# Keys, values and output projection as three products of high and low parts, in one decoder trunk

## The edit

Keys, values and output projection take `product3` as well. The memory and the mixed heads get high and low parts. All 40 weight blocks of a layer's projections go through three split stages instead of the 16 of queries and cross output through two; the third stage lies in a buffer that only the experts used. Key blocks 1 to 3 stand between the head steps, 4 to 7 behind the heads. ScalarE and VectorE split key blocks 3 to 6 within the head steps. The ring slot of a block is free once its low part is written. The second half of the values fills both of its banks together, two blocks after the scores of each of cross heads 1 and 2. The loads of the next layer's state parameters (`load_ssm`), issued by ScalarE, move behind the splits of the first projection blocks.

```diff
-FILLERS = {0: (0, 1), 1: (1, 0), 3: (1, 1), 5: (2, 0)}
+FILLERS = {0: 1, 2: 2, 4: 3}
+SPLIT_IN_HEADS = {1: 3, 3: 4, 4: 5, 6: 6}
+PAIRS = 3
+K0, OUT0, V0, Q0, V1, O0, SPLITS = 0, 8, 16, 20, 28, 32, 40
...
-        attn_jobs = [k for k in jobs if k[0] in ("q", "o")]
+        attn_jobs = [k for k in jobs if k[0] in ("kv", "out", "q", "o")]
...
         def attn_pair(m):
 
-            return w_hi[:, STAGES - 2 + m % 2, :], w_lo[:, STAGES - 2 + m % 2, :]
+            if m % PAIRS == 2:
+                return ye_lo[:, 0, :], ye_lo[:, 1, :]
+            return w_hi[:, STAGES - 2 + m % PAIRS, :], w_lo[:, STAGES - 2 + m % PAIRS, :]
...
+            def split_cols(bank_name, name, l, cb, out_cb, kq, x, x_rest):
+
+                keys = [(bank_name, l, 2 * out_cb + i) for i in range(2)]
+                banks = [claim(*k) if kq == 0 else bank(k) for k in keys]
+                w, w_rest = split_weights(name, l, cb, kq)
+                for c_ in range(4):
+                    cs_, dst = slice(c_ * P, (c_ + 1) * P), banks[c_ // 2][:, 256 * (c_ % 2):256 * (c_ % 2) + 256]
+                    for k in range(2):
+                        kk = 2 * kq + k
+                        mm = product3(dst, w[:, k, cs_], w_rest[:, k, cs_], x[:, kk, :], x_rest[:, kk, :],
+                                      kk == 0 and c_ % 2 == 0, kk == KC - 1)
...
+            def split_rows(keys, name, l, cb, kq, x, x_rest):
+
+                order = KQ.get(name, range(4))
+                first, last = kq == order[0], kq == order[-1]
+                banks = [claim(*k) if first else bank(k) for k in keys]
+                w, w_rest = split_weights(name, l, cb, kq)
+                for t in range(TT):
+                    ts = slice(t * P, (t + 1) * P)
+                    for k in range(2):
+                        kk = 2 * kq + k
+                        mm = product3(banks[t], x[:, kk, ts], x_rest[:, kk, ts], w[:, k, :], w_rest[:, k, :],
+                                      first and k == 0, last and k == 1)
...
+            def key_block(l, cb, kq):
+                split_cols("kT", "kv", l, cb, cb, kq, memT_hi, memT_lo)
+
+            def value_block(l, cb, kq):
+                split_rows([("v", l, cb, t) for t in range(TT)], "kv", l, 2 + cb, kq, memT_hi, memT_lo)
...
-                key_part(l, 0, (0,))
+                key_block(l, 0, 0)
...
                     if step in FILLERS:
-                        i, half = FILLERS[step]
-                        key_part(l, i, (half,))
+                        key_block(l, 0, FILLERS[step])
...
-                key_part(l, 3)
+                key_block(l, 1, 0)
+                key_block(l, 1, 1)
...
-                key_part(l, 2, (1,))
+                key_block(l, 1, 2)
+                key_block(l, 1, 3)
                 column_sums("ssa", "sqa_ready", sq_a, 2)
-                wait_taken(pe, "ybT", l)
-                pe.wait_ge(s["yc_T"], l + 1)
                 for cb in range(2):
-                    rows_product([("out", l, cb, t) for t in range(TT)], yT, "out", l, cb)
-                for t in range(TT):
-                    value_part(l, 0, t)
+                    for n, kq in enumerate(KQ["out"]):
+                        if cb == 0:
+                            pe.wait_ge(s["mix_lo_ready"], 4 * l + n + 1)
+                        split_rows([("out", l, cb, t) for t in range(TT)], "out", l, cb, kq, mix_hi, mix_lo)
+                for kq in range(4):
+                    value_block(l, 0, kq)
...
                     if hd in (1, 2):
-                        value_part(l, 1, hd - 1)
+                        for kq in range(2 * hd - 2, 2 * hd):
+                            value_block(l, 1, kq)
... ScalarE
+                def attn_w_hi(i):
+
+                    m = SPLITS * l + i
+                    n = job_no[attn_jobs[m]]
+                    act.wait_ge(landed[n % SLOTS], landed_at[n])
+                    if m >= PAIRS:
+
+                        before = attn_stage[m - PAIRS]
+                        if isinstance(before, int):
+                            act.wait_ge(s["attn_w_read"], before)
+                        else:
+                            wait_filled(act, *before)
+                    nc.scalar.copy(attn_pair(m)[0], slot_of(n)).then_inc(s["attn_w_hi"], 1)
...
+                for m in range(PAIRS):
+                    attn_w_hi(K0 + m)
...
+                    if step in SPLIT_IN_HEADS:
+                        attn_w_hi(SPLIT_IN_HEADS[step])
...
-                evacuate(("kT", l, 3), two(kT, 3))
+                wait_taken(act, "ybT", l)
+                mix_part(1)
+                attn_w_hi(K0 + 7)
                 wait_filled(act, "glu", l)
                 free(nc.scalar.activation(glu_s.rearrange("p c s -> p (c s)"), bank(("glu", l)), ACT.Sigmoid), "glu", l)
                 nc.scalar.preload_act_table_set(LOG_EXP)
-                if l + 1 < DEPTH:
-                    load_ssm(l + 1)
+                act.wait_ge(s["yc_T"], l + 1)
+                for kq in (2, 3):
+                    mix_part(kq)
                 act.wait_ge(s["glu_ready"], l + 1)
                 nc.scalar.activation(sq_a.rearrange("p c s -> p (c s)"), gT.rearrange("p c s -> p (c s)"),
                                      ACT.Square).then_inc(s["sqa_ready"], 1)
+                attn_w_hi(OUT0)
                 column_rstd("ssa", 256, rstd_a, "rstda")
+                attn_w_hi(OUT0 + 1)
+                act.wait_ge(s["ya_T"], l + 1)
+                mix_part(0)
+                attn_w_hi(OUT0 + 2)
+                evacuate(("kT", l, 3), two(kT, 3))
+                if l + 1 < DEPTH:
+                    load_ssm(l + 1)
+                for m in range(3, 7):
+                    attn_w_hi(OUT0 + m)
+                row_norm(h, "out", l, lambda: [attn_w_hi(m) for m in (OUT0 + 7, V0, V0 + 1, V0 + 2)])
+                for m in (V0 + 3, Q0, Q0 + 1):
+                    attn_w_hi(m)
... VectorE
-                    for i in range(4):
-                        wait_filled(dve, "normT", "mem", 0, i)
+                    transposed_lo("mem", 0, "mem_norm", 0, ("mem_hi", 0), memT_hi, memT_lo)
...
+                for m in range(PAIRS):
+                    attn_w_lo(K0 + m)
...
+                    if step in SPLIT_IN_HEADS:
+                        attn_w_lo(SPLIT_IN_HEADS[step])
...
+                mix_rest(0)
+                attn_w_lo(K0 + 7)
                 wait_taken(dve, "glu", l)
                 v.tensor_tensor(gT, gT, glu_s, ALU.mult).then_inc(s["glu_ready"], 1)
                 dve.wait_ge(s["glu_ready"], l + 1)
+                mix_rest(1)
+                mix_rest(2)
+                attn_w_lo(OUT0)
                 dve.wait_ge(s["rstda"], l + 1)
...
+                attn_w_lo(OUT0 + 1)
+                mix_rest(3)
+                attn_w_lo(OUT0 + 2)
                 key_rows(2)
-                q0, o0 = 16 * l, 16 * l + 8
+                for m in range(3, 6):
+                    attn_w_lo(OUT0 + m)
                 add_to_h([(("out", l, 0, t), t, 0) for t in range(TT)])
-                attn_w_lo(q0)
-                attn_w_lo(q0 + 1)
+                for m in (OUT0 + 6, OUT0 + 7, V0, V0 + 1):
+                    attn_w_lo(m)
                 add_to_h([(("out", l, 1, t), t, 1) for t in range(TT)])
+                attn_w_lo(V0 + 2)
                 scale_rows(h)
+                for m in (V0 + 3, Q0, Q0 + 1):
+                    attn_w_lo(m)
```

More of the change, by code:

```diff
@@ L218, in plan_banks @@
         use(2, "kT", l, 0)
+        use(1, "kT", l, 1)
         use(7, "ro", l)
@@ L228, in plan_banks @@
                 use(6 + (h - 3) // 4, "so", l, (h - 3) // 4)
[L229 to L232, removed]
+        use(0, "ybT", l)
+        turn[0] = 3
         rot("y", l)
         rot("ssc", l)
+        rot("kT", l, 2)
         rot("kT", l, 3)
@@ L248, in plan_banks @@
             rot("cs", l, h)
-            if h in (1, 2):
-                rot("v", l, 1, h - 1)
+            if h == 1:
+                rot("v", l, 1, 0)
+                rot("v", l, 1, 1)
             if h:
@@ L397, in trunk @@
         yT = sb("yT", KC, S)
+        xT_at = place()
         xT = sb("xT", KC, S)
         sb("w_lo_end", STAGES * SLOT - 2 * KC * S)
+        memT_at = place()
         memT = sb("memT", KC, S)
+        memT_hi = nc.alloc_sbuf_tensor_at("memT_hi", [P, KC, S], F32R, offset=memT_at)
         ckv_at = place()
@@ L408, in trunk @@
         y_lo = nc.alloc_sbuf_tensor_at("y_lo", [P, KC, S], F32R, offset=yT_at)
+        mix_lo = nc.alloc_sbuf_tensor_at("mix_lo", [P, KC, S], F32R, offset=xT_at)
         consts = sb("consts", CONST_W)
@@ L424, in trunk @@
         zone_s = sb("zone_s", 6144)
+        hs_hi_at = place()
         hs_hi = sb("hs_hi", TT, D, dt=F32R)
         hs_lo = nc.alloc_sbuf_tensor_at("hs_lo", [P, TT, D], F32R, offset=hs_at)
+        memT_lo = nc.alloc_sbuf_tensor_at("memT_lo", [P, KC, S], F32R, offset=hs_hi_at)
         ye_lo = sb("ye_lo", 2, D, dt=F32R)
@@ L429, in trunk @@
```

(164 more changed lines are left out.)

16 lines of the change are left out of this document (removed).

## The computation

```python
mem_n = rms_norm(mem, mem_norm_w)                       # (256, 1024), the same in both layers
for i in range(2):
    ...                                                 # S5, retention and stick-breaking groups -> y_a, y_b, y_c
    y = concat([rms_norm(y_a, gain), y_b, rms_norm(y_c, gain)])
    h = h + y @ w_out[i]                                # output projection
    q = rms_norm(h, cross_norm_w[i]) @ w_q              # cross-attention, 4 heads
    k, v = split(mem_n @ w_kv)                          # keys and values of the memory
    h = h + softmax(q k^T / 16) v @ w_o
    h = h + (swiglu(rms_norm(h)) if i == 0 else moe_swiglu(rms_norm(h)))   # dense, then top 2 of 8 experts
return rms_norm(h, final_norm_w)
```

## Where the time went without the edit

| | before |
|---|---|
| median of 3 runs | 1613.5 us (1613.49 to 1614.46) |
| the profiled execution: time, span | 1618.32 us, 1616.5 us |
| PE, DVE, ACT busy in the span | 95%, 67%, 54% |
| mean granted TensorE clock | 0.975 |
| chain that ended last: PE, DVE, ACT | 91%, 4%, 3% |

### Its profile

The page is one execution under the profiler, slowest core; times in us unless marked ns, Lnnn a source line. Parts: engine busy times, 40 slices in busy tenths (PEclk is TensorE's granted clock), DMA queues, the critical chain, the costliest instruction groups (busy, mean ns, idle before and its releaser), DMA issues.

```text
span 1616.5 us, 18715 instructions
## 1 busy us (share of the span) xinstructions
PE 1536.1 (95%) x6849; PEld 1203.1 (74%) x6849; DVE 1082.9 (67%) x1145; ACT 874.8 (54%) x1279; POOL 56.7 (4%) x70
## 2 busy tenths in 40 slices
PE   7998998899998999998889999999999999999996
PEld 6665575688886757666778888888888888888885
DVE  5946232557453844222469898888989899888995
ACT  3223333543443213332457777777777777777774
POOL 0000000067000000000000000000000000000000
PEclk9998999899999999999879999999999999999998
DMA  8431442366552351352349999899999999999991
GB/s 292 168 91 53 145 165 84 105 208 199 179 184 77 135 152 53 117 161 89 115 157 359 382 372 378 304 367 378 371 343 332 371 367 387 334 335 380 364 386 72
DMA packets 201658, 384.34 MB, mean 238 GB/s; under 512 B 20442, under 2 KB 62170, under 8 KB 201562
## 3 DMA queue, kind: packets, MB, share of 16 engines
q1 hardware_dynamic: 196982, 382.38, 67.6%
q10 hardware_dynamic: 4580, 0.71, 0.2%
HBM read 381.98 MB, written 1.05 MB: 237 GB/s over the span
## 4 chain that ended last, share of the span: by engine, by line
PE 91%; DVE 4%; ACT 3%; issue 1%; DMA 0%; SPq 0%; ACTq 0%; DVEq 0%
PE ps L809 20%; PE ps L811 20%; PE ps L810 20%; PE ps L837 8%; PE ps L851 7%; PE ps L869 3%; PE ps L930 1%; PE ps L1289 1%; PE ps L1305 1%; PE ps L1112 1%; PE ps L1095 1%; PE ps L1236 1%; DVE w_lo L1783 1%; PE ps L822 1%; PE ps L983 0%
## 5 line engine op out<-in xcount | busy, mean ns | idle before, releaser
L1783 DVE TENSOR_TENSOR w_lo<-ring,w_hi 128x2048 fp32r<-128x2048 f32 x264 | 590.1, 2286 | 47.5 <-ACT w_hi L1682 47.0
L1682 ACT CAST w_hi<-ring 128x1024 fp32r<-128x1024 f32 x528 | 513.2, 1053 | 3.2 <-PE ps L811 2.8
L809 PE MATMUL ps<-w_hi,x_hi 128*128 128x512 f32 x944 | 375.7, 398 | 4.0 <-DVE x_lo L1809 4.0
L811 PE MATMUL ps<-w_lo,x_hi 128*128 128x512 f32 x944 | 369.2, 391 | 0.0
L810 PE MATMUL ps<-w_hi,x_lo 128*128 128x512 f32 x880 | 343.8, 391 | 0.0
L809 PEld LDWEIGHTS ps<-w_hi,x_hi 128*128 128x128 f32 x944 | 178.5, 189 | 41.1 <-issue 4.8
L811 PEld LDWEIGHTS ps<-w_lo,x_hi 128*128 128x128 f32 x944 | 178.3, 189 | 38.3
L810 PEld LDWEIGHTS ps<-w_hi,x_lo 128*128 128x128 f32 x880 | 166.4, 189 | 33.1
L809 PE MATMUL ps<-w_hi,h_hi 128*128 128x512 f32 x440 | 172.4, 392 | 3.7 <-DVE h_lo L2280 3.7
L811 PE MATMUL ps<-w_lo,h_hi 128*128 128x512 f32 x440 | 171.9, 391 | 0.0
L810 PE MATMUL ps<-w_hi,h_lo 128*128 128x512 f32 x440 | 171.8, 391 | 0.0
(11 more groups left out here) (278 smaller groups left out, 1755.2 us busy)
## 6 DMA issues: line engine op xcount, KB each, us to landing
ring<-in_w_expert_gu SPq DMA_DIRECT2D x320, 512.0 KB, 6.3
ring<-in_w_expert_down SPq DMA_DIRECT2D x176, 512.0 KB, 6.8
ring<-in_w_in SPq DMA_DIRECT2D x44, 512.0 KB, 5.5
ring<-in_w_dense_gu SPq DMA_DIRECT2D x88, 256.0 KB, 3.4
ring<-in_w_cross_kv SPq DMA_DIRECT2D x32, 512.0 KB, 4.4
ring<-in_w_expert_gu SPq DMA_DIRECT2D x64, 256.0 KB, 5.3
ring<-in_w_dense_down SPq DMA_DIRECT2D x22, 512.0 KB, 4.5
ring<-in_w_out SPq DMA_DIRECT2D x16, 512.0 KB, 3.9
```

Of the source, the lines that this page charges most:

```text
L809: nc.tensor.matmul(dst, x, w, start=first, stop=False, skip_group_check=True)
L811: return nc.tensor.matmul(dst, x, w_rest, start=False, stop=last, skip_group_check=True)
L1682: nc.scalar.copy(w_hi[:, (p * JOBS_P + i) % STAGES_E, :], slot_of(BASE + i)).then_inc(s["hi_ready"], 1)
L1783: v.tensor_tensor(w_lo[:, st:st + 2, :], ring[:, s0:s0 + 2, :], w_hi[:, st:st + 2, :].bitcast(F32), ALU.subtract).then_inc(s["lo_ready"], 1)
```

## Forecast, written ahead of the run

TensorE was taken to bound both layers where the change acts. Terms of -29 + 5.6 + 3.5 - 2 gave -22 us; 3 us off for unseen waits left -19 us: 1594.5 us, range 1585 to 1606.

## On the chip

Run time stayed within half a per cent, up by 0.31%.

The changed kernel takes 1620.2 us (median of 7 runs, 1619.8 to 1621.8) where the kernel before took 1614.5 us beside it (7 runs, 1613.5 to 1618.3). The ratio is 1.0031, with a 95% interval of 1.0020 to 1.0043: slower by 0.3%, where 1.2% faster was forecast. The two profiled executions lie closer together, with spans of 1616.5 and 1618.2 us, because the profiled execution of before, with 1618.3 us, was the slowest of its seven. So the traces account for 1.7 us of the 5.7 us; the rest is a difference between executions of before that these two traces don't contain.

A forecast was written before the change was run, and what follows sets the result against it.

The forecast's parts named there:

- Saved work on TensorE: Per layer, three products replacing float32 matmuls save 5.1 us in projection, 5.1 in values, 4.3 in keys; 29 us together.
- Streaming of the extra splits covered by TensorE: 24 more weight blocks a layer, 1.22 us each on VectorE, hide under the 2.8 us a block keeps TensorE busy.
- a wait at every new block: Slower case: all 48 new blocks waited for, 59 us against 29 us saved, about 1643 us; slower given chance 0.07.
- the first projection blocks and the last value blocks: Splits behind a crowded elementwise tail cost 1.5 us a layer, those behind the row norm 1.3 us a layer.
- The memory's low parts ahead of the state inputs cost 1.5 us: In layer 0, writing the memory's low parts before the state inputs was charged 1.5 us.
- Keys and heads, and the moved loads: Keys save 4.3 us a layer, some 2 us lost to VectorE in layer 0; loads leaving the chain return about 2 us.
- The 3 us for unseen waits: Allowance over the whole kernel: 3 us taken off the summed gain of 22 us, leaving 19 us.

## Review

### Why the prediction was wrong

The main cause first: the change saved on TensorE what was forecast, but it put new waits on TensorE's path in three places, and the forecast priced them at 1.5 us or not at all. One stands at the start of layer 0, one ahead of the first block of the key stream in both layers, one at the start of the dense feed-forward. With an order changed in two of these places and one bank number in the third, and all the work kept, the kernel took 1592.6 us, 0.986 of the kernel before; as the change was made it took 1620.2 us, 1.0031 of it.

- **Saved work on TensorE: right.** The forecast priced three products of 512 columns at 0.70 us against 0.858 us of the float32 matmul. For the output projection with the first half of the values that is 7.7 us a layer; the stage fell from 41.2 to 34.3 us in both layers, 6.9 us, with a wait of about 0.75 us for a low part still in it. The second half of the values, between the cross-attention heads, stands in a stage that shrank by 2.9 us in layer 1.
- **Streaming of the extra splits covered by TensorE: right, but for the first key block.** For 80 split blocks TensorE waited four times for a low part, 9.2 us in all. The strongest way to a slower kernel that the forecast named, a wait at every new block, didn't happen. The forecast charged the first projection blocks and the last value blocks with 1.5 and 1.3 us a layer; the projection's wait was about 0.75 us a layer, and no value block was waited for. The first key block it charged with nothing, and there 7.7 of the 9.2 us were lost. Its split had no matmuls of its own stream to hide under: it stood behind ScalarE's gate evacuation and a 1.28 us table load, so TensorE waited 3.84 us in each layer and then ran much of the block at the lower clock. The stage ahead of the first head grew by 5.7 and 5.0 us. With the high parts of the first three key blocks moved ahead of the gate evacuation alone, that stage fell to 3.75 and 3.8 us, and the kernel took 1603.5 us.
- **"The memory's low parts ahead of the state inputs cost 1.5 us": this step failed by most.** The stage grew by 12.6 us, 8.9 us of it one wait of TensorE. The forecast gives no working for its 1.5 us; they are less than the 3.7 us that the eight low parts take, and a wait for VectorE to come to them is not among the terms. VectorE was building a table until 50.4 us, in the order that the program fixes, while the transposes that fill the banks were done at 41.6 us. The eight low parts are cheap; the place in the order was not. With the state inputs ahead of the memory's transposes alone, the 12.3 us came back and the kernel took 1606.8 us.
- **A term that the sum didn't have: the rotation of the banks.** The change takes the banks behind the heads from another starting number, with one more among them, and so shifted every bank after them; the first dense product then waited for all eight low parts of its input, 8.40 us. With another bank for the last transposes alone the wait was 5.76 us. The 2.6 us are read from the traces; the kernel took 1618.4 us, and a gain of that size is not clear of the noise in the times.
- **Keys and heads, and the moved loads: the right way, but smaller.** The forecast kept 2.3 us of the keys' saving in layer 0, all 4.3 us in layer 1, and 2 us for the loads that leave the chain in layer 0. The heads and the work behind them shrank by 3.4 us in layer 0 and by 2.1 us in layer 1. With all three changes of order and bank, and the first key block counted in, it is 4.1 and 3.6 us against 4.3 and 4.3 us forecast. What each of these parts did was not run by itself.
- **The 3 us for unseen waits** stood against some 24 us: the stages' growth of 12.6 + 5.7 + 5.0 us and the 2.6 us of the bank, less the 1.5 us that were priced.

That the kernel with the waits taken out or shortened (1592.6 us) lands near the forecast (1594.5 us) doesn't bear the forecast out: it is another kernel, and the forecast's sum charged waits at the projection and the value blocks with 5.6 us, of which 1.5 us came.

What stays open is small: the router's stage takes 50.5 us in the changed kernel and 48.1 us before, at a mean clock of 0.70 against 0.75, and it took 47.9 us at 0.79 with the key splits moved alone; nothing here shows why the clock falls there more in one kernel than in another.

### What to carry to other kernels

When a PSUM bank gets a second reader, the bank is freed by the later of the two, so look at where that reader's engine stands in its own program at that time, not only at how long the read takes. A stream whose preparation is covered in the steady state still has a first block: put the preparation of that block as early in its engine's order as its inputs allow, and not just ahead of the consumer. After any change in the number of banks taken from a rotation, check which banks later stages share. The losses here went away, or shrank, by orders and a bank number, with no work removed.

### What the runs showed of the hardware

An idle stretch of TensorE can cost more than its own length. In the changed kernel TensorE idled 3.84 us ahead of the first key block of layer 0, and the block's matmuls of 256 columns then stood 0.21 us apart; with the splits moved ahead there was no idle time and they stood 0.12 us apart. The block took 5.5 us instead of 2.9 us. Windows of the changed kernel for the second half of the state inputs, behind 8.9 us of idle time, and for the first key block in layers 0 and 1 (busy time of PE, PEld, DVE, ACT, POOL with records; clock; DMA share, GB/s):

```profile
51.50:56.30 4.80, 4.77 (x17) 3.65 (x17) 4.59 (x10) 1.76 (x3) 0.00 (x0) 0.50 0.00 0
117.90:123.40 5.50, 5.47 (x25) 5.28 (x25) 2.15 (x2) 1.42 (x3) 0.00 (x0) 0.50 0.72 265
611.90:616.50 4.60, 4.54 (x25) 4.43 (x25) 2.19 (x2) 1.46 (x3) 0.00 (x0) 0.63 0.67 233
```

The granted clock of 0.50 is the lower of the two levels, 1.2 GHz; with the splits moved ahead the block of layer 0 has 1.00, which is 2.4 GHz. In layer 1 the same wait of 3.84 us cost less, 4.6 us at a mean of 0.63, so the price of such a wait is not one number. The Trainium skill, "TensorE: Matmul & The Clock Gate", section "What's actually happening", says the same: throttled is the state of an array that has been idle, and activity releases the throttle. By that rule a wait at a stage's start is paid a second time in the first matmuls, and the trace agrees: 3.84 us of wait made the stage of layer 0 5.7 us longer, though the block has less work at full clock than the half bank before (2.9 against 3.5 us).
